# A round of one score tile and one expert pick: the second group's attention beside the first group's first picks

## The chip, the cores and the metric

The kernel runs on 8 cores of one Trainium2 chip. Each core has its own engines: TensorE (PE in the rows, PEld its weight loads), VectorE (DVE), ScalarE (ACT), GpSimd (POOL) and SyncE (SP, which here only issues transfers). The metric is device microseconds of the slowest core, the median of several runs.

## What is computed

One layer of an encoder for 512 tokens of width 1024: attention with two kinds of heads, a mixture of single-neuron experts (PEER) and a gated embedding. Cut to what matters here:

```python
n = rms_norm(h)
qf, kf, vf, f_logit, qd, kd, vd = split(n @ w_in)
o_f = softmax(qf kf + forget terms, causal) @ vf             # 8 "fox" heads
o_d = (softmax1 - lam * softmax2) @ vd                       # 8 differential heads, then a norm
h += concat(o_f, o_d) @ w_out
# PEER: 8 heads, 16 experts a head, of 128 x 128 experts
n = rms_norm(h)
q = (n @ w_query).reshape(tokens, 8, 2, 128)
s = einsum('thcd,hckd->thck', q, sub_keys)
top_s, top_i = top_k(s, 16)                                  # for each of the two halves
best_s, pos = top_k(top_s[:, :, 0, :, None] + top_s[:, :, 1, None, :], 16)
idx = top_i's pair at pos;  g = softmax(best_s)
act = gelu(einsum('td,thkd->thk', n, expert_in[idx])) * g
h += einsum('thk,thkd->td', act, expert_out[idx])
h += sigmoid(rms_norm(h) @ w_gate) * (p @ w_ple)
```

## The kernel before

Each core owns 64 tokens, in two **groups** of 32. All 512 tokens' keys and values are projected on every core, in 16 **units** (4 of values for differential heads, 8 of keys, 4 of values for fox heads), each with one 512 KB block of weights. SP brings the blocks into a ring of 3 raw buffers (`w_raw`); ACT makes the high part of a block (`high_part`, L947) and POOL or DVE the low part (`low_part`, L494) into a ring of 5, and PE multiplies high and low parts (L582 to L593). Key units also need squares and an inverse norm on ACT (L1013, L1019, L1021).

The attention of a group is 6 **score tiles**: 4 of head pairs and 2 of four fox heads each. A tile is a product with the keys on PE (`tile_scores`, L656 or L665), the maximum on DVE (`score_max`, L1327), the exponentials on ACT (`weights`, L1026), a diagonal of inverse sums on DVE (`weight_diag`, L1347), the turning of the weights on PE (`turn_weights`, L681), a copy on DVE (`weights_out`, L1355) and the product with the values on PE (`times_values`, L705). The first group's tiles are 0 to 5 and run between the key units; the second group's are 6 to 11.

After a group's tiles come its output product (`project_diff` and `project_fox`, L724), the residual (`lift`), its norm (`own_columns`, `own_mean`, `own_norm`), and the tokens' copy to four quarters of the partitions (`copy_tokens`, L813). A **query step** `query_step(k)` (L724 with `w_query`) makes the queries of four heads for one group's 32 tokens in 64 matmuls; `query_scores(k)` (L798) scores them with the two halves' 128 sub-keys; `choose(k)` on DVE (L1490 to L1528) finds the 16 best experts. Choices 0 and 1 are the first group's, 2 and 3 the second's: 64 **picks** in all, 16 from each choice, 32 for each group.

A pick j is one gather: POOL issues it (L532), and it brings for 128 rows (32 tokens by 4 heads) an expert's input and output vector, 128 x 2048 numbers, 1.05 MB, into one of 6 **slots**. Two slots are the `first_ring`; four are the `late_ring`, which lies where `w_o`, the weights of the output product, lay. So a gather into the late ring waits for `h_ps`, the end of the second group's output product. With the rows there, DVE makes the dot products (`expert_dot`, L1544), ACT the gelu (`activate`, L1104), DVE spreads it into a matrix (`expert_spread`, L1554), and PE sums up the output vectors (8 matmuls, L928). That sum frees the slot (semaphore `summed`). In DVE's order the spread of pick j-1 stands behind the dot of pick j.

The order of each engine's work is written out by hand, one program per engine. Around the change it is: units and first group's tiles; output, norm, queries and choice of the first group (`choose(0)`), with gathers 0 and 1 issued as soon as the units are done; all six tiles of the second group; its output and norm; then 64 picks, with the steps of choices 1 to 3 beside picks at places given by small tables: `QUERY_AT = {1: 3, 2: 6, 3: 10}`, `CHOOSE_AT = {7: 1, 16: 2, 24: 3}` (pick: choice), `COPY_AT`. A choice stands whole behind a dot. SP brings `w_query` in four parts, the second when a count of units is projected (L466), and the weights of the last stage (`w_p`, `w_g`) when the second group's attention is done.

## Time and profile before

| what | us |
|---|---|
| median of 3 runs | 432.92 (432.47 to 433.35) |
| profiled execution, its own time | 429.82 |
| its span, core 2, the slowest | 427.7 |
| spans of the eight cores | 419.7 to 427.7 |
| PE busy, core 2 | 274.7 (64%) |
| DVE busy | 200.4 (47%) |
| POOL busy | 120.9 (28%) |
| ACT busy | 102.4 (24%) |
| bytes moved, core 2 | 104.39 MB, mean 244 GB/s |

No engine is busy for more than two thirds of the span, and the mean rate of the transfers is far from the highest seen in any slice of it; so the shares over the whole span say little. The page's slices show stages: up to about 150 us PE is 0.9 busy and more, and from about 200 us the transfers move 310 to 346 GB/s in most slices, 67.11 MB of them on POOL's queue, the gathers. Between lies a stretch with neither. Rows are read by stretch, then, and the chain that ends each stretch is followed by the bracket at a row's end: the idle time of that engine ahead of the instruction, and what ended it. PE's granted clock is told as a share of 2.4 GHz: 0.50 is its lower level, 1.2 GHz.

### The profile page before, as it was taken

What the parts mean: (1) busy time and instruction counts of PE and PEld (TensorE: products, weight loads), DVE (VectorE), ACT (ScalarE), POOL (GpSimd) and SP (SyncE); (2) the same over time, 40 slices, a digit from 0 to 9 for tenths busy, and PEclk for the clock granted to TensorE, in tenths of its full rate; (3) what the DMA queues carried; (4) which work ended last, traced back from release to release, by engine and by line L of the source; (5) the groups of instructions that cost most, each with busy time, mean ns of one, the idle gap of its engine ahead of it and who ended that gap; (6) DMA issues with size and microseconds to landing.
All of it is one profiled execution on the core that took longest, in us unless ns stands there. A gap on an engine that the chain in (4) does not pass through costs nothing.

```text
span 427.7 us, 5152 instructions; the slowest of 8 cores (419.7 to 427.7 us)
## 1 busy us (share of the span) xinstructions
PE 274.7 (64%) x1952; PEld 156.2 (37%) x1952; DVE 200.4 (47%) x531; ACT 102.4 (24%) x235; POOL 120.9 (28%) x102
## 2 busy tenths in 40 slices
PE   5999998999797977875166175373243433333655
PEld 2777586877565544562023032010000100000222
DVE  1773456432222192233123835876944544544453
ACT  4660155555500111112000211311201400000014
POOL 3002449536500010004111023334143443433310
PEclk9999999999999895558576758555555555555599
DMA  6969899431066019508999856979999999999980
GB/s 187 268 151 327 254 316 340 168 98 51 0 196 198 2 50 319 222 0 244 327 337 339 333 198 221 341 254 334 329 310 316 336 346 342 346 338 342 341 314 25
DMA packets 20393, 104.39 MB, mean 244 GB/s; under 512 B 3417, under 2 KB 4329, under 8 KB 11666
## 3 DMA queue, kind: packets, MB, share of 16 engines
q0 software_dynamic: 9360, 67.11, 45.6%
q1 hardware_dynamic: 11010, 36.96, 27.1%
q8 instruction: 15, 0.25, 0.2%
q14 instruction: 8, 0.07, 0.1%
HBM read 103.79 MB, written 0.28 MB: 243 GB/s over the span
## 4 chain that ended last, share of the span: by engine, by line
PE 42%; DMA 31%; DVE 15%; issue 8%; ACT 3%; POOL 1%; SPq 0%; DVEq 0%; POOLq 0%
DMA late_ring<-in_experts,idx 18%; DMA first_ring<-in_experts,idx 9%; PE banks L724 7%; PE banks L928 4%; PE banks L582 3%; PE banks L584 3%; PE banks L583 3%; PE banks L589 3%; PE banks L593 2%; PE banks L590 2%; DMA x_sb<-in_x 2%; PE banks L681 2%; PE banks L705 2%; PE banks L602 2%; DMA w_raw<-in_w_blocks 2%
## 5 line engine op out<-in xcount | busy, mean ns | idle before, releaser
L928 PE MATMUL banks<-late_ring,spread 128*32 128x256 f32 x336 | 42.3, 593 | 70.7 <-DVE spread L1554 70.6
L532 POOL DMA_INDIRECT late_ring<-in_experts,idx x41 | 44.9, 1096 | 118.9 <-PE banks L928 79.3
L1544 DVE CUSTOM_DVE_ANT_0 late_ring<-x_dup,late_ring 128x1024 f32<-128x1024 f32 x42 | 51.4, 1224 | 54.5 <-DMA late_ring<-in_experts,idx 54.5
L928 PE MATMUL banks<-first_ring,spread 128*32 128x256 f32 x176 | 22.5, 601 | 54.2 <-DVE spread L1554 54.1
L532 POOL DMA_INDIRECT first_ring<-in_experts,idx x22 | 24.2, 1098 | 97.6 <-PE banks L928 56.7
L928 PEld LDWEIGHTS banks<-late_ring,spread 128*32 128x32 f32 x336 | 8.3, 135 | 102.4 <-DVE spread L1554 100.9
L1104 ACT ACTIVATE act_z<-z 128x1 f32<-128x1 f32 x64 | 12.5, 202 | 124.7 <-DVE z L1544 124.7
L1544 DVE CUSTOM_DVE_ANT_0 first_ring<-x_dup,first_ring 128x1024 f32<-128x1024 f32 x22 | 26.8, 1222 | 24.4 <-DMA first_ring<-in_experts,idx 24.4
L494 POOL TENSOR_TENSOR w_lo<-w_raw,w_hi 128x1024 fp32r<-128x1024 f32 x12 | 28.6, 2388 | 20.8 <-ACT w_hi L947 20.8
L589 PE MATMUL banks<-w_hi,nT 128*128 128x512 f32 x64 | 28.1, 440 | 5.7 <-POOL w_lo L494 3.2
L928 PEld LDWEIGHTS banks<-first_ring,spread 128*32 128x32 f32 x176 | 4.3, 136 | 69.3 <-DVE spread L1554 68.6
L1554 DVE TENSOR_SCALAR spread<-con,act_z,g_all 128x32 f32<-128x32 f32 x64 | 19.0, 297 | 19.1 <-ACT act_z L1104 19.1
L582 PE MATMUL banks<-nT,w_hi 128*128 128x512 f32 x64 | 26.9, 421 | 0.0
L590 PE MATMUL banks<-w_lo,nT 128*128 128x512 f32 x64 | 26.1, 407 | 0.0
L593 PE MATMUL banks<-w_hi,nT 128*128 128x512 f32 x64 | 26.0, 406 | 0.0
L584 PE MATMUL banks<-nT,w_lo 128*128 128x512 f32 x64 | 25.1, 392 | 0.0
L583 PE MATMUL banks<-nT,w_hi 128*128 128x512 f32 x64 | 25.0, 390 | 0.0
L724 PE MATMUL banks<-w_query,n2T 128*32 128x256 f32 x256 | 20.4, 488 | 2.5 <-issue 2.5
L947 ACT CAST w_hi<-w_raw 128x1024 fp32r<-128x1024 f32 x16 | 16.7, 1045 | 19.9 <-DMA w_raw<-in_w_blocks 19.9
L512 POOL TENSOR_TENSOR k_lo<-k_sq,k_hi 128x512 fp32r<-128x512 f32 x8 | 11.0, 1375 | 26.8 <-ACT k_hi L1013 26.8
L589 PEld LDWEIGHTS banks<-w_hi,nT 128*128 128x128 f32 x64 | 12.5, 196 | 11.4 <-POOL w_lo L494 4.0
L1026 ACT ACTIVATE p_sb<-p_sb,small 128x256 f32<-128x256 f32 (+1 forms) x12 | 7.4, 616 | 34.6 <-DVE small L1332 34.6
(203 smaller groups left out, 450.7 us busy)
## 6 DMA issues: line engine op xcount, KB each, us to landing
w_raw<-in_w_blocks SPq DMA_DIRECT2D x16, 512.0 KB, 8.3
w_query<-in_w_query SPq DMA_DIRECT2D x4, 2048.0 KB, 11.0
wq_sb<-in_w_q SPq DMA_DIRECT2D x4, 1024.0 KB, 14.1
w_o<-in_w_out SPq DMA_DIRECT2D x1, 4096.0 KB, 21.2
w_g<-in_w_gate SPq DMA_DIRECT2D x1, 4096.0 KB
x_sb<-in_x SPq DMA_DIRECT2D x3, 512.0 KB, 9.3
rel_bias<-rel_rows SPq DMA_DIRECT2D x4, 256.0 KB
sk<-in_sub_keys SPq DMA_DIRECT2D x1, 1024.0 KB, 14.3
```

Source lines behind the costliest of these rows:

```text
L494: nc.gpsimd.tensor_tensor(w_part(1, b), w_raw[:, b % RAW_RING, :], w_part(0, b).bitcast(F32), ALU.subtract).then_inc(lo_made, 1)
L532: nc.gpsimd.indirect_dma_start(out=gathered_rows(j, 0, 2 * D), out_offset=None, in_=experts, in_offset=bass.IndirectOffsetOnAxis(ap=idx[:, ...
L582: nc.tensor.matmul(in_halves(own), hi, n_h, start=first, stop=False)
L583: nc.tensor.matmul(in_halves(own), hi, n_l, start=False, stop=False)
L584: t = nc.tensor.matmul(in_halves(own), lo, n_h, start=False, stop=last)
L589: nc.tensor.matmul(own, n_h, hi, start=first, stop=False)
L590: nc.tensor.matmul(own, n_h, lo, start=False, stop=False)
L593: t = nc.tensor.matmul(own, n_l, hi, start=False, stop=last)
L724: t = nc.tensor.matmul(banks[quarter(r), bank, at_col:at_col + width], stationary(c), weight(c, r), start=(c == first), stop=(c == last))
L928: t = nc.tensor.matmul(banks[quarter(r), Y_BANKS[j // GROUP_PICKS], 0:QUARTER_D], spread[:, j % 2, :], gathered_rows(j, D + r * QUARTER_D, ...
L1544: nc.vector.tensor_tensor_reduce(out=rows_in, in0=x_dup[j // GROUP_PICKS][:], in1=rows_in, scale=1.0, scalar=0.0, op0=ALU.mult, op1=ALU.ad ...
L1554: nc.vector.tensor_scalar(spread[:, j % 2, :], ident4, act_z[:, j:j + 1], g_all[:, j:j + 1], ALU.mult, ALU.mult).then_inc(spread_ready, 1)
```

## The change

The change moves work, and computes the same.

1. **Slots.** `place_of(j)`: the first 8 picks alternate between the two slots of the first ring; from pick 8 on, the picks go round all six. So the late ring is first used by pick 8 (it was pick 2), and the wait for `h_ps` stands there.
2. **Rounds.** Six rounds, r = 0 to 5, take the place of the second group's tiles as a block. A round holds the parts of the score tiles (tile 6 + r's product with the values, later tiles' scores and weights ahead of it), the dot of pick r, the spread and the sum of pick r - 1. In rounds 4 and 5 the query step of choice 1 and its turning are added.
3. **Beside picks 6 to 15.** The fox tiles' value products, the output product and norm of the second group come at picks 6 to 9 (`FOX_AT`, `OUT_AT`, `TURN_AT`); query steps 2 and 3 at picks 11 and 15. `choose` becomes a generator in four parts, one part a pick, from picks 7, 15 and 20.
4. **Before the first choice.** In the last two units the query product, its turning and scores stand later (the scores ahead of the last chunk), and the first score tile behind the last unit; the first choice is taken in parts with the norm, maxima and diagonals of tiles 6 and 7 between them.
5. **Key stage.** A table, `BESIDE`, makes the high and low parts of the weight blocks one or two key steps earlier; SP loads two blocks ahead of its wait for `q_ps` in place of one.

```diff
+FIRST_PICKS = 4 * FIRST_RING
...
+AHEAD_PICKS = GROUP_TILES
...
-        QUERY_AT = {1: 3, 2: 6, 3: 10}
-        CHOOSE_AT = {7: 1, 16: 2, 24: 3}
-        COPY_AT = (14, 18)
+        QUERY_AT = {2: 11, 3: 15}
+        CHOOSE_FROM = {1: 7, 2: 15, 3: 20}
+        FOX_AT, OUT_AT, TURN_AT = 6, 7, 8
+        BESIDE = {0: (8,), 1: (9,), 2: (10, 11), 3: (12,), 4: (13,), 5: (14,), 6: (15,)}
...
+        def place_of(j):
+
+            return j % FIRST_RING if j < FIRST_PICKS else (j - FIRST_PICKS + FIRST_RING) % RING
...
# SP
-                load_block(K_BLOCK + 3)
+                for b in range(K_BLOCK + 3, K_BLOCK + SPLIT_RING):
+                    load_block(b)
                 sp.wait_ge(q_ps, 1)
-                load_block(K_BLOCK + 4)
                 sp.dma_start(w_o[:], w_out.rearrange("(c p) n -> p c n", p=P)).then_inc(wo_in, 16)
...
# POOL
-                    if j == FIRST_RING:
+                    if j == FIRST_PICKS:
                         pool.wait_ge(h_ps, GROUPS)
-                    if j >= RING:
-                        pool.wait_ge(summed, j - RING + 1)
+                    if pick_before(j) is not None:
+                        pool.wait_ge(summed, pick_before(j) + 1)
...
# PE
+                for r in range(GROUP_TILES):
+                    s = GROUP_TILES + r
+                    if pair_of(s) is not None:
+                        times_values(s)
+                    if s + 3 < S_TILES:
+                        tile_scores(s + 3)
+                    if s + 2 < S_TILES:
+                        turn_weights(s + 2)
+                    if r == PAIRS:
+                        query_step(1)
+                        sub_means(1)
+                    if r == PAIRS + 1:
+                        turn_query(1)
+                    if r:
+                        sum_pick(r - 1)
+                sum_pick(AHEAD_PICKS - 1)
...
# ACT, key steps
                     if n < 2 * PAIRS:
                         key_squares(n)
-                    if K_BLOCK + 3 + n < BLOCKS:
-                        high_part(K_BLOCK + 3 + n)
+                    for b in BESIDE.get(n, ()):
+                        high_part(b)
                     if 1 <= n <= PAIRS:
                         weights(n - 1)
...
# DVE
+                for r in range(AHEAD_PICKS):
+                    s = GROUP_TILES + r
+                    if s + 2 < S_TILES:
+                        score_max(s + 2)
+                    weights_out(s)
+                    if s + 2 < S_TILES:
+                        weight_diag(s + 2)
+                    if r == PAIRS + 1:
+                        diff_out(1)
+                    expert_dot(r)
+                    if r == 0:
+                        expert_weights(0)
+                    else:
+                        expert_spread(r - 1)
+                expert_spread(AHEAD_PICKS - 1)
...
+                for j in range(AHEAD_PICKS, PICKS):
...
                     expert_dot(j)
-                    if 0 < j < PICKS - 1:
+                    if AHEAD_PICKS < j < PICKS - 1:
                         expert_spread(j - 1)
-                    if j in CHOOSE_AT:
-                        choose(CHOOSE_AT[j])
...
+                    for k, at_pick in CHOOSE_FROM.items():
+                        if j == at_pick:
+                            choices[k] = choose(k)
+                        if at_pick <= j < at_pick + CHOOSE_PARTS:
+                            next(choices[k], None)
```

Two places show how the order moves. On ACT in the key stage (L947 before and L985 after is the cast of a weight block, and `raw_in0` says that the block in buffer 0 of the raw ring has come; `p_sb` is a row of exponentials of the first tile; `k_ri` a key unit's inverse norm) it is before:

```order
L1013 ACTIVATE k_sq<-banks 128x512 [waits k_mean,proj_done]
L1013 ACTIVATE k_hi<-banks 128x512
L947 CAST w_hi_72<-w_raw 128x1024 [waits proj_done,raw_in2]
L1026 ACTIVATE p_sb,total<-p_sb,small 128x256 [waits s_shift]
L1019 ACTIVATE k_ri<-banks,small 128x512 [waits k_ready,k_mean]
L1021 ACTIVATE k_ri<-k_ri 128x512 [waits k_ln]
L1013 ACTIVATE k_sq<-banks 128x512 [waits k_mean,proj_done]
L1013 ACTIVATE k_hi<-banks 128x512
L947 CAST w_hi_72<-w_raw 128x1024 [waits proj_done,raw_in0]
```

and now:

```order
L1058 ACTIVATE k_ri<-banks,small 128x512 [waits k_mean]
L1060 ACTIVATE k_ri<-k_ri 128x512 [waits k_ln]
L1052 ACTIVATE k_sq<-banks 128x512 [waits k_mean,proj_done]
L1052 ACTIVATE k_hi<-banks 128x512
L985 CAST w_hi_72<-w_raw 128x1024 [waits proj_done,raw_in0]
L1065 ACTIVATE p_sb,total<-p_sb,small 128x256 [waits s_shift]
L1058 ACTIVATE k_ri<-banks,small 128x512 [waits k_ready,k_mean]
L1060 ACTIVATE k_ri<-k_ri 128x512 [waits k_ln]
```

The cast of the block in buffer 0 stood behind the third key step's squares, and now stands behind the second's, ahead of the first tile's exponentials.

On DVE, where the rounds are (L1544 before and L1600 after is the dot of a pick, L1554 and L1610 the spread, `gathered2` says that the slot numbered 2 is filled), the first picks stood before:

```order
L1544 ISA first_ring,z<-x_dup_131,first_ring 128x1024 [waits gathered0,dup_out]
L1544 ISA z 128x1
L1544 ISA first_ring,z<-x_dup_131,first_ring 128x1024 [waits gathered1]
L1544 ISA z 128x1
L1554 TENSOR_SCALAR spread<-con,act_z,g_all 128x32 [waits g_step,act_ready]
L1544 ISA late_ring,z<-x_dup_131,late_ring 128x1024 [waits gathered2]
L1544 ISA z 128x1
L1554 TENSOR_SCALAR spread<-con,act_z,g_all 128x32 [waits g_step,act_ready]
```

and now, the third round's dot and spread and the fourth round:

```order
L1600 ISA first_ring,z<-x_dup_131,first_ring 128x1024 [waits gathered0]
L1600 ISA z 128x1
L1610 TENSOR_SCALAR spread<-con,act_z,g_all 128x32 [waits g_step,act_ready]
L1378 ISA p_sb,small<-banks,f_mask 128x512 [waits mask_in,pT_done,s_done]
L1378 ISA small 128x1
L1383 TENSOR_SCALAR small<-small 128x1 [waits s_max]
L1406 COPY pT<-banks 128x256 [waits o_done,pT_done]
L1390 RECIPROCAL inv<-total 128x1 [waits p_ready]
L1394 TENSOR_SCALAR p_sb<-p_sb,inv 128x512 [waits t_inv]
L1600 ISA first_ring,z<-x_dup_131,first_ring 128x1024 [waits gathered1]
L1600 ISA z 128x1
L1610 TENSOR_SCALAR spread<-con,act_z,g_all 128x32 [waits summed,g_step,act_ready]
```

The dots of the first picks stood together behind the second group's tiles, with the third to sixth in the late ring; now a score tile's instructions stand ahead of each dot, and dots 2 and 3 read the first ring's two slots again. The spread stands behind the next dot in both.

And on POOL, the first gathers, before:

```order
L532 DMA first_ring<-in_experts,idx 128x2048 [waits proj_done,idx_ready]
L532 DMA first_ring<-in_experts,idx 128x2048 [waits idx_ready]
L532 DMA late_ring<-in_experts,idx 128x2048 [waits h_ps]
L532 DMA late_ring<-in_experts,idx 128x2048 x3
L532 DMA first_ring<-in_experts,idx 128x2048 [waits summed] x2
```

and now:

```order
L549 DMA first_ring<-in_experts,idx 128x2048 [waits proj_done,idx_ready]
L549 DMA first_ring<-in_experts,idx 128x2048 [waits idx_ready]
L549 DMA first_ring<-in_experts,idx 128x2048 [waits summed] x6
L549 DMA late_ring<-in_experts,idx 128x2048 [waits h_ps,idx_ready]
L549 DMA late_ring<-in_experts,idx 128x2048 x3
```

Gathers 2 to 7 wait for a sum each (`summed`), and the wait for `h_ps` stands at the ninth gather, where it stood at the third.

## Rows read from the trace of the kernel before

**Rows 1.** Windows, core 2: busy time (count) by engine, clock, DMA share, GB/s.

```profile
core 2: us, PE busy (x) PEld busy (x) DVE busy (x) ACT busy (x) POOL busy (x), PEclk, DMA share, GB/s
157.00:198.00 41.00, 32.04 (x251) 21.14 (x249) 13.43 (x46) 5.84 (x15) 2.24 (x3) 0.58 0.53 181
198.00:230.00 32.00, 11.69 (x130) 5.07 (x134) 10.86 (x24) 4.38 (x14) 9.05 (x9) 0.67 0.98 328
230.00:270.00 40.00, 23.15 (x248) 9.55 (x246) 21.99 (x67) 7.13 (x22) 10.10 (x9) 0.67 0.74 267
270.00:300.00 30.00, 12.35 (x80) 2.81 (x76) 22.61 (x82) 6.38 (x16) 10.61 (x10) 0.50 0.90 308
300.00:320.00 20.00, 7.13 (x56) 1.41 (x56) 14.89 (x44) 3.10 (x10) 6.04 (x6) 0.50 0.94 321
320.00:400.00 80.00, 28.60 (x210) 5.83 (x204) 37.55 (x80) 9.89 (x32) 29.82 (x26) 0.50 0.99 339
```

**Rows 2.** Line L1544, 320 to 400: ns min/median/max, first and last start.

```profile
L1544 DVE CUSTOM_DVE_ANT_0 late_ring<-x_dup,late_ring x18: 1224/1225/1274, 321.2 to 399.5; 128x1024 f32<-128x1024 f32 x18
L1544 DVE CUSTOM_DVE_ANT_0 first_ring<-x_dup,first_ring x8: 1216/1224/1226, 335.0 to 393.6; 128x1024 f32<-128x1024 f32 x8
```

**Rows 3.** Timeline, ACT, key stage: start, duration, engine, line, operation, [idle before, releaser].

```profile
67.36 0.51 ACT L1026 ACTIVATE p_sb<-p_sb,small 128x256 f32<-128x256 f32 x1 [0.43 <-DVE small L1332]
...
68.56 0.69 ACT L1019 ACTIVATE k_ri<-banks,small 128x512 f32<-128x512 f32 x1 [0.60 <-PE banks L637]
...
74.31 1.05 ACT L947 CAST w_hi<-w_raw 128x1024 fp32r<-128x1024 f32 x1 [1.47 <-DMA w_raw<-in_w_blocks]
```

**Rows 4.** Timeline, SP, key stage: the load of the output weights.

```profile
51.74 0.53 SPq L455 DMA_DIRECT2D w_o<-in_w_out  x1
```

**Rows 5.** Line L589 (PE), 112 to 120: idle before it, us and times.

```profile
  POOL w_lo L494: 3.2, 2
```

**Rows 6.** Timeline, first choice to the late ring's first gather.

```profile
139.53 5.35 PE L724 MATMUL banks<-w_query,n2T 128*32 128x256 f32 x64 [2.46 <-issue]
...
147.89 1.45 PE L813 MATMUL banks<-n_sb,con 32*128 32x256 f32 x4
...
148.02 0.49 DVE L1490 MAX8 v<-banks 128x8 f32<-128x128 f32 x2 [9.90 <-PE banks L798]
...
157.66 1.11 POOL L532 DMA_INDIRECT first_ring<-in_experts,idx  x1 [39.96 <-DVE idx L1469]
...
157.67 1.28 DVE L1189 COPY v_f<-banks 128x512 f32<-128x512 f32 x2
...
197.81 0.93 POOL L532 DMA_INDIRECT late_ring<-in_experts,idx  x1 [37.79 <-PE banks L724]
```

**Rows 7.** Timeline, DVE: maxima and a diagonal of second group's tiles.

```profile
165.07 0.69 DVE L1327 CUSTOM_DVE_ANT_0 p_sb<-banks,rel_bias 128x512 f32<-128x512 f32 x1 [3.94 <-PE banks L656]
...
166.06 0.31 DVE L1347 TENSOR_SCALAR diag<-con,inv,small 128x64 f32<-128x64 f32 x1
...
170.31 0.69 DVE L1327 CUSTOM_DVE_ANT_0 p_sb<-banks,rel_bias 128x512 f32<-128x512 f32 x1 [3.60 <-PE banks L656]
...
176.38 0.69 DVE L1327 CUSTOM_DVE_ANT_0 p_sb<-banks,f_mask 128x512 f32<-128x512 f32 x1 [4.43 <-PE banks L665]
```

**Rows 8.** Timeline of one pick: dot and next issue; a table load.

```profile
295.47 1.22 DVE L1544 CUSTOM_DVE_ANT_0 first_ring<-x_dup,first_ring 128x1024 f32<-128x1024 f32 x1 [2.22 <-DMA first_ring<-in_experts,idx]
...
298.35 0.94 POOL L532 DMA_INDIRECT late_ring<-in_experts,idx  x1 [2.72 <-PE banks L928]
...
302.60 1.28 ACT L1104 ACT_TABLE_LOAD   x1
```

**Rows 9.** Line L532 (POOL), issues from 235 to 270: time to landing.

```profile
DMA to landing us min/median/max: 5.6/6.6/7.6
```

**Rows 10.** Timeline, DVE: first and last instruction of the second choice.

```profile
236.29 0.48 DVE L1490 MAX8 v<-scores 128x8 f32<-128x128 f32 x2
...
244.39 0.18 DVE L1469 SCALAR_TENSOR_TENSOR idx<-key 128x16 uint32<-128x16 f32 x1
```

## What the change will do to the time

> **What bounds the kernel now.** I read the clock and span of every core first (core 2 is the slowest, 427.7 us; the profiled execution took 429.82 us, the median of the runs is 432.92 us, so I work out the change of core 2's span and add it to 432.92), then the stretches of core 2 in order, since the shares of busy time mix stages with different limits.
>
> From 320 to 400 us the DMA engines are 0.99 busy at 339 GB/s while PE is busy 28.6 of 80 us [rows 1]; 26 dots start there [rows 2], so a pick takes 80/26 = 3.08 us, which is what its 1.05 MB of expert rows need at that rate. The picks are a DMA stage, and no engine bounds them. Before it there is a stage in which the DMA engines have little to do: gathers 0 and 1 go out at about 158 us, and the third, the first into the late ring, only at 197.81, after 37.79 us in which POOL waited for PE's `w_out` product (L724), the end of the second group's attention [rows 6]. That stage is bound by a chain of score tiles. Between 198 and 320 us the gathers run, but at 328, 267, 308 and 321 GB/s [rows 1], less than the 339 that they could have. Against 339 these four stretches lose 1.0 + 8.5 + 2.7 + 1.1 = 13.3 us (a stretch's length times one minus the ratio of the rates). Most of it lies where the choices of the next 16 picks stand whole on DVE: the second choice runs from 236.29 to 244.57 without a dot [rows 10], 8.3 us.
>
> So the change can gain in two places: picks done before the late ring opens, and the 13.3 us lost behind that point. What it costs is time before the opening.
>
> **The key stage: +5.9 us at the start of the first choice.** The diff splits weight blocks earlier. On ACT the cast of block 9 (buffer 0 of the raw ring) now stands ahead of the first tile's exponentials (`weights(0)`, L1026 before) and of the second key unit's inverse norm (L1019). Before, these ran at 67.36 and 68.56, and the cast waited 1.47 us for its block until 74.31 [rows 3]. The block cannot come earlier: it is queued on SP behind the 4 MB of `w_o`, issued at 51.74 [rows 4], and the new order of SP's loads leaves that as it was. So the cast now holds ACT until 74.31 + 1.05 = 75.36, and the exponentials start there instead of at 67.36: +8.0 us, with DVE's diagonal, PE's turning of the tile and the next key units queued behind. The earlier splits give back the two waits for a low part at the end of the stage, 3.2 us [rows 5]: +4.8. This passes on in full to the query product: SP issues the second half of `w_query` when a unit of the projection is done, and the product starts when it lands (at 139.53, after 2.46 us of waiting [rows 6]), now at 144.3. From there to the first choice it was 148.02 - 139.53 = 8.5 us; one more chunk of the last unit and a projection order that puts more between make it about 9.6 by counting PE's rows. The first choice starts at 148.02 + 4.8 + 1.1 = 153.9: **+5.9 us**. Bounds: +8 if nothing is given back, and -2.2 if ACT does not wait (rival B).
>
> **From the first choice to the opening of the late ring: +28.8 us.** Before it took 197.81 - 148.02 = 49.8 us [rows 6]. After, six rounds stand there, each with a score tile, a dot, the spread of the pick before and its sum, and only the two first slots hold gathers. DVE has `expert_spread(r-1)` behind `expert_dot(r)`. So the sum of pick r frees a slot, the gather of r+2 goes out into it, the dot of r+2 waits for it, the spread of r+1 stands behind that dot, and the sum of r+1 behind the spread. When gather r+2 goes out, gather r+1 has landed already (its dot came before the spread of r): one transfer is in flight at a time, though there are two slots. One link of this chain is the wait for a lone gather, 5.6 us from issue to landing at the shortest [rows 9], and the way from the dot's start to the next issue, 298.35 - 295.47 = 2.88 us at half clock [rows 8]: 8.5 us. A score tile's own round was 170.31 - 165.07 = 5.2 us for a pair and 6.1 us for the fox tiles [rows 7], so the tiles fit beside the link and set nothing; so does the query product that comes in the fifth round, 64 matmuls, 5.35 us [rows 6].
>
> - Lead-in, to the end of the first sum: the choice as before, 9.6 (148.02 to 157.66, [rows 6]); a maximum and a diagonal for two tiles put inside it, 2 x 1.3 (165.07 to 166.37, [rows 7]); the two copies of v_f, 1.3 [rows 6]; two pair rounds, 10.5; dot, spread and sum, 2.6 (2.88 less the 0.3 us from the sum's end to the issue): 26.7. The two copies of the tokens on PE, 1.45 each [rows 6], now stand between the first score tiles and hold the second maximum: 29.6. I take 30, bounds 26 (rounds at full clock; the granted clock of 157 to 198 us was mostly half) and 32.
> - Four links, sum 0 to sum 4: 4 x 8.5 = 34. Bounds by the median landing of the same stretch, 6.6: 38, and below by rival C.
> - Tail: the seventh gather lands 5.6 + 0.3 after sum 4, the eighth 3.1 behind it, and the spread of pick 6 stands behind the dot of pick 7; dot, spread and sum 2.6; half of a `w_out` product 2.7 (half of the 64 matmuls of the same shape, [rows 6]); the issue 0.3: 14.6.
>
> Together 78.6, against 49.8: **+28.8 us**; the late ring opens at about 232.5. The Trainium skill ("DMA: Bandwidth & Descriptors", section "Anatomy of one DMA — SWDGE (gpsimd) path") gives such a transfer some 2.0 us plus its bytes at 436 GB/s, an estimate of 4.4 us for 1.05 MB; by it the link is 7.3 and the forecast 6 us lower. The shortest landing of this trace is 1.2 us longer than that, and the measurement decides.
>
> **Six picks fewer behind the opening: -18.5 us.** Before, 62 gathers followed the opening, now 56: 6 x 3.08. The loads that start with the end of attention (`w_p`, `w_g`) stand as close to the opening as before, so their share is the same in both.
>
> **What was lost behind the opening: -10 us.** The choices come in four parts of at most about 3 us each, a pick apart; the query products stand apart from them. Six slots hold 6 x 3.08 - 8.5 = 10 us of cover, more than one part or one query product of 5.35 us. Of 13.3 us I leave 3.3 for the new work beside picks 6 to 10 (half the output product, norm, own queries). Bounds: 0 and -13.3.
>
> ACT now loads a table twice in most rounds, 1.28 us each [rows 8]: 2.56 us, exponentials 0.9 and gelu 0.2 make 3.7 us. That lies beside the 5.6 us of the gather's landing and costs nothing; without that cover it would be 2.6 us a round.
>
> Sum: 5.9 + 28.8 - 18.5 - 10 = **+6.2 us**, a span of 433.9 us, and by the median **439.1 us** (+1.4%).
>
> **The rivals.**
> - B, the key stage does not slip: something other than the cast of block 9 held the exponentials, or their delay is taken up by slack further on, and the earlier splits do what they are meant to. Against it stands the 74.31 of the block's arrival; for it, that no row shows how much slack the key units after it have. The choice then comes 2.2 us earlier than before: 439.1 - 8.1 = 431.0 us, a little faster.
> - C, the other side, faster: the gather's landing is hidden in the rounds, which run at the pace of the fox tiles, 6.1 us, as the plan of "a tile beside a pick" wants. It needs a landing of 6.1 - 2.9 = 3.2 us or two gathers in flight. From that point the four links cost 24.4, not 34: 439.1 - 9.6 = 429.5 us. Against it: no gather landed in under 5.6 us [rows 9], and the order on DVE. The Trainium skill ("ScalarE: Activation LUTs", section "What ACT_TABLE_LOAD costs") adds a drain of 1.38 us to a load of 1.28 us and would make ACT's round 6.4 us; by it case C stands at 431 us, and case A is as it was.
> - D, the later stretch gains nothing: the moved work (output, norm, queries beside picks 6 to 15, two more queries) lets the ring run empty as the whole choices did. 439.1 + 10 = 449.1 us. For it: the sums stand behind that work on PE at half clock. Against: no single piece is over 5.4 us.
>
> **How the numbers follow.** The forecast (A) 60%, B 12%, C 10%, D 13%, other mixtures 5%. A's own range, from its bounds (lead-in -4 to +2, links +4, key stage +2, later -3.3 to +4), is 433 to 446. For 8 in 10 I go from 430.5, which takes in B, to 447.5, which leaves C and most of D out. A difference of 0.2% (432.1 to 433.8) is about what a measurement of this kernel can tell from no change. Faster: C, most of B: 0.18. Same: the edges of A and B: 0.07. Slower: 0.75.
>
> **What would show it.** The trace after should show: ACT's cast of a weight block waiting for DMA until about 74 us, directly ahead of the exponentials; no wait for `w_lo` at the end of the key stage; the first choice near 154 us; dots 2 to 6 on DVE about 8.5 us apart, each after some 6 us of waiting for `first_ring`; DMA low until the first gather into `late_ring` at about 233 us; from there about 335 GB/s with no stretch like 230 to 270. I am wrong if the exponentials start near 67 us (B), if the six dots are 6 us apart (C), or if the rate behind the opening stays near 310 GB/s (D).

## The result, and the profile after

The changed kernel took 448.63 us (median of 4 runs, 446.08 to 454.32), the kernel of before 432.7 on the same chip: 1.035 times as long, with an interval of 1.030 to 1.040. Forecast were 439.1 us and a range to 447.5: right in the sign, too small by more than half, and the time lies 1 us above the range. On a second chip the same two kernels took 442.3 and 429.4 us (1.033, 1.028 to 1.038). One of the four runs, 454.32, shows two cores at a clock of 0.67 to 0.68 where the others had 0.71 and more; here and below the ratios leave such runs out.

The profiled execution took 446.08 us; its slowest core is core 4 (444.2 us). I read core 2, which was the slowest before (427.7) and now spans 443.0: +15.3 us, where +6.2 was worked out. Line numbers are those of the changed kernel: L985 is the cast of a block, L1065 the exponentials, L1600 the dot, L1610 the spread, L866 the sum, L549 the gather.

ACT in the key stage, answering to [rows 3] (start, duration, engine, line, operation, idle before and its releaser):

```profile
75.34 1.04 ACT L985 CAST w_hi<-w_raw 128x1024 fp32r<-128x1024 f32 x1 [4.90 <-DMA w_raw<-in_w_blocks]
...
76.29 0.50 ACT L1065 ACTIVATE p_sb<-p_sb,small 128x256 f32<-128x256 f32 x1
```

The cast of block 9 now waits 4.90 us for its block, ahead of the exponentials, which start at 76.29 (67.36 before; 75.36 forecast). The query product and the first choice, answering to [rows 6]:

```profile
144.38 3.66 PE L741 MATMUL banks<-w_query,n2T 128*32 128x256 f32 x64
...
152.57 0.50 DVE L1540 MAX8 v<-banks 128x8 f32<-128x128 f32 x2 [9.91 <-PE banks L813]
```

They stood at 139.53 and 148.02: the choice comes 4.6 us later (5.9 forecast). From there gathers 2 to 8, on POOL:

```profile
183.57 0.94 POOL L549 DMA_INDIRECT first_ring<-in_experts,idx  x1 [26.14 <-PE banks L866]
192.00 0.94 POOL L549 DMA_INDIRECT first_ring<-in_experts,idx  x1 [7.50 <-PE banks L866]
200.79 0.94 POOL L549 DMA_INDIRECT first_ring<-in_experts,idx  x1 [7.85 <-PE banks L866]
210.19 0.94 POOL L549 DMA_INDIRECT first_ring<-in_experts,idx  x1 [8.46 <-PE banks L866]
218.41 0.94 POOL L549 DMA_INDIRECT first_ring<-in_experts,idx  x1 [7.28 <-PE banks L866]
219.65 0.94 POOL L549 DMA_INDIRECT first_ring<-in_experts,idx  x1 [0.30 <-issue]
237.27 0.94 POOL L549 DMA_INDIRECT late_ring<-in_experts,idx  x1 [16.69 <-PE banks L741]
```

Gathers 2 to 6 leave 8.2 to 9.4 us apart, and the late ring opens at 237.27 (197.81 before). On DVE, dot 2, spread 1, and the dots of picks 6 and 7:

```profile
189.56 1.23 DVE L1600 CUSTOM_DVE_ANT_0 first_ring<-x_dup,first_ring 128x1024 f32<-128x1024 f32 x1 [6.70 <-DMA first_ring<-in_experts,idx]
...
190.71 0.30 DVE L1610 TENSOR_SCALAR spread<-con,act_z,g_all 128x32 f32<-128x32 f32 x1
...
225.78 1.23 DVE L1600 CUSTOM_DVE_ANT_0 first_ring<-x_dup,first_ring 128x1024 f32<-128x1024 f32 x1 [8.46 <-DMA first_ring<-in_experts,idx]
...
230.50 1.23 DVE L1600 CUSTOM_DVE_ANT_0 first_ring<-x_dup,first_ring 128x1024 f32<-128x1024 f32 x1 [3.28 <-DMA first_ring<-in_experts,idx]
```

The spread of pick 1 follows the dot of pick 2 within 1.15 us, and that dot had waited 6.70 us for its gather: the chain that was forecast. The four lone gathers of this stretch (issued from 183 to 211 us), answering to [rows 9]:

```profile
DMA to landing us min/median/max: 5.3/5.9/6.6
```

Behind the opening, windows of core 2 answering to [rows 1] (columns as there):

```profile
198.00:237.00 39.00, 19.95 (x252) 10.01 (x252) 9.45 (x22) 6.70 (x14) 3.75 (x4) 0.68 0.54 168
237.00:270.00 33.00, 7.29 (x56) 2.78 (x60) 15.44 (x54) 7.12 (x13) 8.71 (x9) 0.54 0.99 335
270.00:300.00 30.00, 16.80 (x212) 7.14 (x204) 18.98 (x61) 7.89 (x20) 7.64 (x7) 0.73 0.78 261
300.00:320.00 20.00, 11.98 (x68) 3.39 (x64) 18.04 (x64) 5.34 (x13) 7.80 (x7) 0.50 0.95 304
320.00:340.00 20.00, 7.05 (x60) 1.27 (x56) 9.41 (x21) 1.42 (x7) 9.01 (x8) 0.50 0.98 313
340.00:400.00 60.00, 21.93 (x160) 4.75 (x164) 28.31 (x61) 8.68 (x26) 22.93 (x19) 0.50 0.99 335
```

From 198 to 237 the transfers stand at 168 GB/s: the chain, and behind it the last two gathers and the first of the last stage's loads. The first 33 us behind the opening run at 335 GB/s; 270 to 300 us is as poor as 230 to 270 us was before. Against 339 GB/s the four stretches from 237 to 340 lose 0.4 + 6.9 + 2.1 + 1.5 = 10.9 us; before it was 13.3. DVE's waits at the spread (us in total, times) say where engines hold each other:

```profile
L1610 DVE TENSOR_SCALAR spread<-con,act_z,g_all x64: 292/298/302, 178.5 to 432.9; 128x32 f32<-128x32 f32 x64
...
  ACT act_z L1143: 13.8, 5
```

The longest of the five is that of spread 11. PE's query product for choice 2, ACT's copy of its queries, and the spread, which waits for the gelu behind that copy:

```profile
267.95 4.85 PE L741 MATMUL banks<-w_query,n2T 128*32 128x256 f32 x64
...
272.88 0.47 ACT L1117 ACTIVATE q_own<-banks,small 128x256 f32<-128x256 f32 x1 [8.23 <-PE banks L741]
...
274.90 0.30 DVE L1610 TENSOR_SCALAR spread<-con,act_z,g_all 128x32 f32<-128x32 f32 x1 [6.72 <-ACT act_z L1143]
```

The sum of pick 11, and with it a slot, waits for this spread. Gathers 15 to 17 on POOL:

```profile
264.35 1.21 POOL L549 DMA_INDIRECT late_ring<-in_experts,idx  x1 [7.53 <-PE banks L866]
268.98 0.94 POOL L549 DMA_INDIRECT late_ring<-in_experts,idx  x1 [3.42 <-PE banks L866]
...
276.20 1.28 POOL L549 DMA_INDIRECT late_ring<-in_experts,idx  x1 [6.28 <-PE banks L866]
```

### The profile page after: what moved, and what is told of

It is laid out like the page before. It is cut to its first block, busy times and chain, and to the rows that moved or that the text cites. A ratio compares the mean times of both kernels' runs of the same rounds, so it can differ in the third digit from the quotient of the medians.

```text
span 444.2 us, 5166 instructions; the slowest of 8 cores (436.6 to 444.2 us)
## 1 busy us (share of the span) xinstructions
PE 277.9 (63%) x1952; PEld 157.4 (35%) x1952; DVE 199.9 (45%) x531; ACT 117.7 (26%) x247; POOL 119.8 (27%) x102
## 4 chain that ended last, share of the span: by engine, by line
DMA 39%; PE 35%; DVE 14%; issue 8%; ACT 2%; SPq 1%; POOL 1%; DVEq 0%; POOLq 0%
DMA late_ring<-in_experts,idx 20%; DMA first_ring<-in_experts,idx 9%; DMA w_raw<-in_w_blocks 9%; PE banks L741 5%; PE banks L866 5%; PE banks L606 3%; PE banks L610 3%; PE banks L607 3%; PE banks L599 2%; PE banks L601 2%; PE banks L600 2%; DVE late_ring L1600 2%; DVE spread L1610 2%; DMA rel_rows<-rel_sb 2%; PE banks L828 1%
## 5 line engine op out<-in xcount | busy, mean ns | idle before, releaser
L866 PE MATMUL banks<-late_ring,spread 128*32 128x256 f32 x304 | 38.0, 589 | 71.7 <-DVE spread L1610 71.7
L1600 DVE CUSTOM_DVE_ANT_0 late_ring<-x_dup,late_ring 128x1024 f32<-128x1024 f32 x38 | 46.4, 1222 | 47.1 <-DMA late_ring<-in_experts,idx 46.7
L866 PE MATMUL banks<-first_ring,spread 128*32 128x256 f32 x208 | 26.1, 597 | 64.6 <-DVE spread L1610 64.5
L549 POOL DMA_INDIRECT late_ring<-in_experts,idx x37 | 39.6, 1069 | 95.8 <-PE banks L866 78.8
L549 POOL DMA_INDIRECT first_ring<-in_experts,idx x26 | 29.6, 1139 | 130.3 <-PE banks L866 95.5
L1600 DVE CUSTOM_DVE_ANT_0 first_ring<-x_dup,first_ring 128x1024 f32<-128x1024 f32 x26 | 31.8, 1222 | 50.5 <-DMA first_ring<-in_experts,idx 50.3
L866 PEld LDWEIGHTS banks<-late_ring,spread 128*32 128x32 f32 x304 | 7.5, 134 | 99.5 <-DVE spread L1610 98.6
L512 POOL TENSOR_TENSOR w_lo<-w_raw,w_hi 128x1024 fp32r<-128x1024 f32 x12 | 28.5, 2386 | 35.0 <-ACT w_hi L985 35.0
L866 PEld LDWEIGHTS banks<-first_ring,spread 128*32 128x32 f32 x208 | 5.2, 136 | 80.3 <-DVE spread L1610 79.3
L599 PE MATMUL banks<-nT,w_hi 128*128 128x512 f32 x64 | 28.4, 444 | 0.0
L1610 DVE TENSOR_SCALAR spread<-con,act_z,g_all 128x32 f32<-128x32 f32 x64 | 19.0, 297 | 16.3 <-ACT act_z L1143 16.2
L600 PE MATMUL banks<-nT,w_hi 128*128 128x512 f32 x64 | 26.0, 407 | 0.0
L985 ACT CAST w_hi<-w_raw 128x1024 fp32r<-128x1024 f32 x16 | 16.6, 1046 | 30.2 <-DMA w_raw<-in_w_blocks 30.2
L741 PE MATMUL banks<-w_query,n2T 128*32 128x256 f32 x256 | 19.3, 468 | 0.0
L698 PE MATMUL banks<-diag,p_sb 128*128 128x64 f32 x48 | 10.3, 379 | 9.6 <-DVE diag L1398 9.6
L698 PEld LDWEIGHTS banks<-diag,p_sb 128*128 128x128 f32 x48 | 10.2, 295 | 14.6 <-DVE diag L1398 7.9
```

The lines of the kernel that those rows point to most:

```text
L512: nc.gpsimd.tensor_tensor(w_part(1, b), w_raw[:, b % RAW_RING, :], w_part(0, b).bitcast(F32), ALU.subtract).then_inc(lo_made, 1)
L549: nc.gpsimd.indirect_dma_start(out=gathered_rows(j, 0, 2 * D), out_offset=None, in_=experts, in_offset=bass.IndirectOffsetOnAxis(ap=idx[:, ...
L599: nc.tensor.matmul(in_halves(own), hi, n_h, start=first, stop=False)
L600: nc.tensor.matmul(in_halves(own), hi, n_l, start=False, stop=False)
L741: t = nc.tensor.matmul(banks[quarter(r), bank, at_col:at_col + width], stationary(c), weight(c, r), start=(c == first), stop=(c == last))
L866: t = nc.tensor.matmul(banks[quarter(r), Y_BANKS[j // GROUP_PICKS], 0:QUARTER_D], spread[:, j % 2, :], gathered_rows(j, D + r * QUARTER_D, ...
```

## The experiments

Before and each variant were timed in turn on one chip; ratios are to the kernel of before on that chip (429 to 433 us), and the changed kernel's own ratio is 1.033 to 1.035. It did not run on the chips of e1 to e3, e13 and e14, so a gain against it is there a difference of two ratios.

**One edit of the changed kernel undone or altered.**

*e1_old_keys.* The key stage as before.

```diff
-                    for b in BESIDE.get(n, ()):
-                        high_part(b)
+                    if K_BLOCK + 3 + n < BLOCKS:
+                        high_part(K_BLOCK + 3 + n)
```

(and the same on POOL, with ACT's first early cast and SP's loads back in the old order). 

> The changed kernel with the key stage of before (weight blocks split, and loaded by SP, in the old order); all else as changed. Theory (the cast of block 9 ahead of the first tile's exponentials holds ACT and all that follows): the exponentials start near 67 us instead of 77, the first choice near 148 instead of 155, the late ring opens 7 to 8 us earlier, and the time falls from 448.6 to about 441 us. Rival (the slip is taken up by slack in the later key units or by the landing of the second half of w_query): the first choice moves by less than 2 us and the time stays above 446 us.

437.56 us, 1.021 (1.018 to 1.024): some 5 us less than the change, where 7 to 8 were expected. Its core 2, exponentials on ACT, first choice on DVE, opening on POOL (one line further down here):

```profile
66.72 0.51 ACT L1065 ACTIVATE p_sb<-p_sb,small 128x256 f32<-128x256 f32 x1 [0.43 <-DVE small L1383]
...
147.22 0.50 DVE L1540 MAX8 v<-banks 128x8 f32<-128x128 f32 x2 [10.82 <-PE banks L814]
...
230.64 0.94 POOL L550 DMA_INDIRECT late_ring<-in_experts,idx  x1 [15.43 <-PE banks L742]
```

The exponentials are back at 67, 9.6 us earlier; the choice comes 5.4 us and the opening 6.6 us earlier. The theory holds, and some 5 us are left at the end.

*e2_spread_first.* The swap on DVE.

```diff
-                    expert_dot(r)
-                    if r == 0:
-                        expert_weights(0)
-                    else:
-                        expert_spread(r - 1)
+                    if r:
+                        expert_spread(r - 1)
+                    expert_dot(r)
+                    if r == 0:
+                        expert_weights(0)
```

> The changed kernel with one swap on DVE in the six rounds: the spread of pick r-1 ahead of the dot of pick r. Theory (the rounds are a chain of lone gathers because the spread stands behind the next dot): two gathers are in flight, the rounds run at a score tile's pace of 5.2 to 6.1 us in place of 8.2, the late ring opens 8 to 10 us earlier, time about 440 us. Rival (the two slots and the landing set the pace, the order of spread and dot doesn't matter): rounds stay at 8 us, time 448 us.

432.41 us, 1.008 (1.006 to 1.011): 10 us less. Gathers 2 to 8 of its core 2 on POOL:

```profile
182.94 0.94 POOL L549 DMA_INDIRECT first_ring<-in_experts,idx  x1 [26.18 <-PE banks L866]
188.43 0.94 POOL L549 DMA_INDIRECT first_ring<-in_experts,idx  x1 [4.56 <-PE banks L866]
195.36 0.94 POOL L549 DMA_INDIRECT first_ring<-in_experts,idx  x1 [6.00 <-PE banks L866]
201.33 1.99 POOL L549 DMA_INDIRECT first_ring<-in_experts,idx  x1 [5.03 <-PE banks L866]
208.45 1.50 POOL L549 DMA_INDIRECT first_ring<-in_experts,idx  x1 [5.13 <-PE banks L866]
211.40 0.94 POOL L549 DMA_INDIRECT first_ring<-in_experts,idx  x1 [1.45 <-PE banks L866]
224.93 0.94 POOL L549 DMA_INDIRECT late_ring<-in_experts,idx  x1 [12.59 <-PE banks L741]
```

Gathers 2 to 6 are 6.4 us apart on average (8.7 in the changed kernel), and the way from gather 2 to the opening is 42.0 us, not 53.7. The order of two instructions on one engine made the chain: with the same two slots and the same transfers it is gone.

*e3_spaced.* Query steps and choices further apart.

```diff
-        QUERY_AT = {2: 11, 3: 15}
-        CHOOSE_FROM = {1: 7, 2: 15, 3: 20}
+        QUERY_AT = {2: 15, 3: 20}
+        CHOOSE_FROM = {1: 7, 2: 19, 3: 24}
...
-        COPY_AT = (22, 24)
+        COPY_AT = (23, 26)
```

> The changed kernel with query steps 2 and 3 at picks 15 and 20 (11 and 15), choices 2 and 3 from picks 19 and 24 (15 and 20), token copies at 23 and 26. Theory (the 12.7 us that the transfers lose behind the opening are lost where query products, norm and choice parts are crowded into picks 7 to 16): 262 GB/s of 270 to 300 us rises above 300, time 3 to 5 us less, about 444.5 us. Rival (the loss comes with each piece wherever it stands, since a query product holds ACT's gelu and PE's sums): the low stretch moves later, time within 1.5 us of 448.6.

436.33 us, 1.016 (1.010 to 1.021): 7 us less than the change, more than expected. On its core 2 the poor stretch went from 261 to 315 GB/s:

```profile
270.00:300.00 30.00, 17.84 (x208) 7.61 (x204) 15.23 (x48) 2.96 (x12) 9.78 (x9) 0.77 0.97 315
```

*e9_query_behind.* On ACT, the copies of queries behind a gelu. PE's query products stay where they were; their turning and scores come a pick later.

```diff
-        QUERY_AT = {2: 11, 3: 15}
+        QUERY_AT = {2: 10, 3: 14}
...
-                        if j == at_pick:
-                            query_out(k)
...
                     activate(j)
+                    for k, at_pick in QUERY_AT.items():
+                        if j == at_pick + 2:
+                            query_out(k)
```

> The changed kernel with query steps 2 and 3 a pick earlier on PE's order (at once behind the sum of picks 10 and 14, which is where they stand now, ahead of the sums of 11 and 15) but with ACT's copies of queries, turned queries and scores each behind the gelu of a later pick, not ahead of the gelu of the same pick. Theory 1 (the loss behind the opening is the gelu held back by the query copy: spreads 11 and 15 wait 7.9 and 4.3 us for ACT): both waits fall under 3 us and the time falls 4 to 7 us, ratio to before about 1.02. Theory 2 (PE's query product itself, ahead of the sums, and DVE's norm and choice parts at picks 7 to 10 hold the ring): ratio stays within 0.004 of 1.033.

436.73 us, 1.017 (1.009 to 1.026). The waits of the spreads on its core 2:

```profile
L1610 DVE TENSOR_SCALAR spread<-con,act_z,g_all x64: 291/298/313, 180.1 to 424.6; 128x32 f32<-128x32 f32 x64
...
  ACT act_z L1143: 3.4, 4
```

13.8 us of waiting for the gelu became 3.4, with the query products at the same picks, and the time fell by some 6 us: theory 1. From the opening to the end its eight cores took 196 to 201 us; on the same chip the changed kernel's took 201 to 205.

*e14_whole_choices.* Each choice whole again, at its first pick, with its softmax and weights as soon behind it as before.

```diff
-                            choices[k] = choose(k)
-                        if at_pick <= j < at_pick + CHOOSE_PARTS:
-                            next(choices[k], None)
-                        if j == at_pick + CHOOSE_PARTS + 1:
+                            for _ in choose(k):
+                                pass
+                        if j == at_pick + 2:
                             expert_weights(k)
```

> The changed kernel with choices 1 to 3 whole, as before, at the first of the four picks (7, 15, 20). The prediction's step (choices in parts give back most of what the transfers lost behind the opening) says 5 us or more slower, ratio to before 1.045 or more. The rival (parts give little; the query copies ahead of the gelu and the nearness of the pieces were what cost, before and after) says within 0.004 of 1.033.

440.08 us, 1.022 (1.013 to 1.031): not 5 us slower. It is some 1% under the change, but the intervals overlap, so a gain is not shown. DVE around the opening, in the changed kernel:

```profile
236.94 0.48 DVE L1540 MAX8 v<-scores 128x8 f32<-128x128 f32 x2
...
248.13 1.23 DVE L1600 CUSTOM_DVE_ANT_0 late_ring<-x_dup,late_ring 128x1024 f32<-128x1024 f32 x1 [10.19 <-DMA late_ring<-in_experts,idx]
...
253.01 1.21 DVE L1600 CUSTOM_DVE_ANT_0 late_ring<-x_dup,late_ring 128x1024 f32<-128x1024 f32 x1
```

and with whole choices:

```profile
230.02 0.48 DVE L1540 MAX8 v<-scores 128x8 f32<-128x128 f32 x2
...
242.05 1.23 DVE L1600 CUSTOM_DVE_ANT_0 late_ring<-x_dup,late_ring 128x1024 f32<-128x1024 f32 x1 [3.76 <-DMA late_ring<-in_experts,idx]
...
246.62 1.23 DVE L1600 CUSTOM_DVE_ANT_0 late_ring<-x_dup,late_ring 128x1024 f32<-128x1024 f32 x1 [1.04 <-DMA late_ring<-in_experts,idx]
```

In the changed kernel DVE stands idle for 10.19 us ahead of dot 8, until the first gather into the late ring has landed, and the other three parts of the choice come behind, between dots that are ready. The whole choice lies in that gap, and dot 8 waits only 3.76 us. That holds for choice 1; what the place of the other two does is not shown.

*e13_loads_later.* SP's late loads held until the output product is done.

```diff
                 sp.wait_ge(o_done, S_TILES)
+                sp.wait_ge(h_ps, GROUPS)
```

> The changed kernel with SP's loads of the last stage's weights held until the second group's output product is done (they went out 12 us before that, while gathers 6 and 7 were in flight). Theory (these loads share the transfers with gathers 6 and 7, and that is why the way from sum 4 to the opening of the late ring took 19.2 us and not 14.6): it takes 15 to 16 us, the ring opens 3 to 4 us earlier, and the time stays within 2 us, since the loads' bytes then stand behind the opening. Rival (something else holds gathers 6 and 7 or the sum behind them): the way stays at 18 us or more.

445.21 us, 1.037 (1.034 to 1.040). On cores 4 to 7 it took, from the issue of gather 6 to the opening, 15.5, 17.3, 16.0 and 18.2 us, against 17.6, 15.9, 19.2 and 16.6 in the changed kernel. The theory isn't borne out: the loads are not shown to be what makes this way long. The traces of all cores show something else. Of each two neighbours (cores 0 and 1, 2 and 3, 4 and 5, 6 and 7) the one whose gather 6 goes out later waits longer for it: from the issue to dot 6 the later ones took 7.1 to 8.0 us in the changed kernel and the earlier ones 5.2 to 5.9; with the loads held it was 7.1 to 7.6 and 5.3 to 5.4, and in e5 (the changed kernel again, next) 5.8 to 7.2 and 5.3 to 5.5. Core 2 is a later one. So the length goes with the neighbour's gathers; that these are the cause was not tried by an edit.

*e5_after_again.* The changed kernel on the second chip, as the base for these. 

> The changed kernel as it is, beside the kernel of before on the chip of this call, so that the single edits have their own base: ratio 1.035 by the first comparison; 1.025 to 1.045 if the spread of the cores' key stage (its block arrives at a different time on each) differs between chips.

 442.3 us, 1.033, as told above.

*e6_three.* e1, e2 and e3 together. 

> The changed kernel with the three edits of the first runs together: key stage of before, spread ahead of dot in the rounds, query steps and choices spaced. Theory (three separate costs: key slip, chain of lone gathers, crowding behind the opening): the gains add up, 6 + 11 + 7 us, to about 0.98 of before. Rival (they overlap: what opens earlier is lost again behind the opening): no better than the best of them, 1.0 of before or more.

425.63 us, 0.991 (0.987 to 0.994). The three edits alone took 1.2%, 2.4% and 1.7% of before off the 1.033, 5.3% in sum; together they take 4.2%. The gains add up but for a fifth, and the changed kernel without its three costs beats the kernel of before. But the spacing alone takes the kernel of before to 0.987 (e4, below), so the six rounds themselves are not shown to gain anything.

**Edits of the kernel of before.**

*e4_before_spaced.*

```diff
-        QUERY_AT = {1: 3, 2: 6, 3: 10}
+        QUERY_AT = {1: 3, 2: 11, 3: 19}
...
-        COPY_AT = (14, 18)
+        COPY_AT = (22, 26)
```

> The kernel of before with query steps 2 and 3 at picks 11 and 19 (6 and 10) and token copies at 22 and 26. Theory of crowding: the stretch of 230 to 270 us (267 GB/s) rises towards 310, time 3 to 5 us less, about 428.5 us. Rival (each piece costs wherever it stands): within 1 us of 432.7.

422.91 us, 0.987 (0.983 to 0.992). Its core 2, windows as in [rows 1]:

```profile
230.00:270.00 40.00, 18.02 (x194) 6.24 (x198) 29.74 (x90) 7.79 (x21) 13.62 (x12) 0.63 0.95 318
270.00:300.00 30.00, 17.80 (x150) 6.16 (x142) 20.69 (x66) 6.54 (x19) 6.76 (x8) 0.61 0.86 302
300.00:320.00 20.00, 8.38 (x62) 1.70 (x58) 9.98 (x26) 1.93 (x9) 9.94 (x9) 0.50 0.98 335
```

230 to 270 us went from 267 to 318 GB/s, with the whole choices where they were; from 198 to 320 us some 6.4 us are lost against 339 GB/s, not 13.3 (198 to 230 us stood at 335). So it was not the choices alone that emptied the ring there.

*e7_parts* (e4 and choices in four parts). 

> The kernel of before with spaced query steps (picks 11 and 19) and, in addition, choices 1 to 3 in four parts, a pick apart, as the change has them. If the whole choices on DVE are what empties the ring, 2 to 4 us less than with the spacing alone (0.987 of before), so 0.980; if the ring's six slots cover a whole choice, the same 0.987 within 0.003.

 421.89 us, 0.983 (0.980 to 0.987): 0.4% under e4 with intervals that overlap; a gain by the parts isn't shown.

*e8_late_split* (e4 and an earlier split from block 12 on, so that block 9 stays behind the exponentials).

```diff
+        BESIDE = {0: (7,), 1: (8,), 2: (9,), 3: (10,), 4: (11, 12), 5: (13,), 6: (14,), 7: (15,)}
```

> The kernel of before with spaced query steps and, in addition, only the last blocks split one key step earlier (from block 12 on), so that ACT never waits for block 9 ahead of the exponentials. Theory: the two waits of PE for a low part (3.2 us) go and all that follows comes 2 to 3 us earlier: 0.981 of before. Rival (the second half of w_query or another chain takes their place): 0.987 as with the spacing alone.

 421.07 us, 0.980 (0.975 to 0.984), as the theory had it, though its interval touches e4's. The traces bear it out: on the eight cores PE's wait for a low part fell from 3.1 to 3.2 us (e4) to 0.2 to 0.3, and the first choice starts at 139.0 to 144.7 us in place of 142.9 to 148.9.

*e10_best* (e4, e7 and e8). 

> The kernel of before with the three edits that helped it: query steps 2 and 3 spaced, choices 1 to 3 in parts, last blocks split a key step earlier. If they are independent: 0.987 for the spacing, 0.004 and 0.008 less for the others, 0.976 of before. If the earlier choice is given back in the later stretch: 0.980.

 418.58 us, 0.975 (0.970 to 0.980), what independent gains would give.

*e11_two_ahead.* e10, and two picks beside the tiles, the spread ahead of the next dot (on DVE; the sums on PE and the gelu on ACT go along).

```diff
+                    if s - DOTS_FROM - 1 in range(AHEAD_PICKS):
+                        expert_spread(s - DOTS_FROM - 1)
+                    if s - DOTS_FROM in range(AHEAD_PICKS):
+                        expert_dot(s - DOTS_FROM)
```

> The same, and two picks of the first group (not six) inside the second group's tiles: dots 0 and 1 beside tiles 9 and 10, so that gathers 2 and 3 go into the first slots while the last tiles run, and the late ring opens for pick 4. The idea of the change without its chain: no gather waits for another. Theory: the opening moves by the two sums, 2.2 us, two picks fewer stand behind it, 6.2 us: 4 us less, 0.967 of before. Rival (the table loads, 1.28 us each way, and the dots stand in the tiles' own chain): the opening moves by 5 us or more and nothing is gained.

415.30 us, 0.966 (0.962 to 0.971): 0.9% under e10, with intervals that just touch. Gathers 2 to 4 on its slowest core:

```profile
180.93 0.94 POOL L548 DMA_INDIRECT first_ring<-in_experts,idx  x1 [25.86 <-PE banks L868]
183.99 0.94 POOL L548 DMA_INDIRECT first_ring<-in_experts,idx  x1 [2.12 <-PE banks L868]
195.27 0.94 POOL L548 DMA_INDIRECT late_ring<-in_experts,idx  x1 [10.34 <-PE banks L740]
```

Gathers 2 and 3 leave while tiles still run, 3 us apart, and the late ring opens 14.3 us after gather 2. No dot among the tiles waits for either.

*e12_two_ahead_behind* (e11 and ACT's copies behind the gelu, as in e9). 

> The best so far (two picks ahead, spaced query steps, choices in parts, last blocks split earlier; 0.966 of before) with ACT's copies of queries, turned queries and scores behind the gelu of a later pick, as it helped the changed kernel. If the gelu held back by the query copy still empties the ring there (295 GB/s of 230 to 270 us): 2 to 4 us less, 0.960. If the spacing has already given the ring its cover: within 0.003 of 0.966.

 416.46 us, 0.966 (0.961 to 0.971): nothing more. The spreads' waits on core 2, in e11 and here:

```profile
  ACT act_z L1125: 16.2, 7
...
  ACT act_z L1125: 0.3, 1
```

16 us of waiting are gone and the ratio is the same: where the pieces stand apart, six slots cover them.

## Why the prediction was half right

**What bounds the kernel.** Right: the picks are transfers, time is won or lost ahead of the opening and in the stretch behind it; 340 to 400 us run at 335 GB/s (339 from 320 to 400 before).

**The key stage, +5.9 us.** Right, +4.6: exponentials 76.3 (75.4), query product 144.4 (144.3), choice 152.6 (153.9; the product took 3.66 us, 5.35 before). e1 shows the cause. Rival B is out.

**The rounds, +28.8 us.** The mechanism was right, and e2 shows it; rival C is out as long as the spread stands where it does. The lead-in was 30.7 us (152.57 to 183.27, the end of the first sum; 30 forecast). The links took (218.41 - 183.57) / 4 = 8.7 us (8.5). Mis-sized was the tail, from the end of sum 4 (218.11) to the opening: 19.2 us, not 14.6. Gather 6 was there after 7.4 us, not 5.6, gather 7 4.7 us behind it, not 3.1, and from dot 7 to the issue it was 6.8, not 5.6 (the half product took 3.60 us, not 2.7). Together +34.9 in place of +28.8. Core 2 is one of the long ones: from the issue of gather 6 to the opening the eight cores took 15.9 to 19.2 us (14.3 by the forecast's terms), and gather 6 was there after 5.2 to 5.9 us on the cores that were ahead of their neighbour. Why two gathers in a row take longer on the others isn't settled (e13).

By this the estimate of 4.4 us for a gather, worked out from the Trainium skill ("DMA: Bandwidth & Descriptors", section "Anatomy of one DMA — SWDGE (gpsimd) path"), stands below each of the four lone gathers of core 2: 5.3 to 6.6 us.

**Six picks fewer, -18.5, and -10 of lost transfer time.** Behind the opening core 2 took 443.0 - 237.27 = 205.7 us, 229.9 before: -24.2, where -28.5 was forecast. The step that failed is "What was lost behind the opening: -10 us": lost time went from 13.3 to 10.9 us, so 2.4 of the 10 came. The term's own bounds, 0 and -13.3, hold this; A's range took them in only as -3.3 to +4 around the -10. Six picks and these 2.4 leave 3.3 of the 24.2 us (18.5 + 2.4 + 3.3). I had the last stage's loads as close to the opening as before; the last one goes out at 225.96, 11.3 us ahead of it (2.6 before). Behind the opening core 2 moved 61.9 MB (301 GB/s over 205.7 us) where it was 69.7 (303 over 229.9): 7.7 less, and six gathers are 6.3, so some 1.4 MB of these loads no longer stand there. That this is worth the 3.3 us isn't shown: e13 put all of them back behind the opening, 64.5 MB on each core, and cores 4 to 7 took 201 to 207 us from there to the end, as they did in the changed kernel (203 to 207).

The failed step rested on a wrong reading of the profile: that DVE's whole choices alone empty the ring, since the poor stretch and the second choice lie together [rows 1, 10]. e4 lifted that stretch with the choices left whole, and e14 made them whole in the changed kernel and did not make it slower. What e9 shows instead is a wait that I didn't read: ACT's copy of the queries stands ahead of the gelu of the same pick, so a query product on PE (4.85 and 4.55 us behind the opening) holds gelu, spread, sum and the slot. It stood in the trace of before, where the spreads of core 2 waited 19.1 us for ACT in nine places, 6.03 of them at 259.05 us, behind a query product of 5.58 us and inside the poor stretch. With the pieces further apart less is lost (e3, e4), and then that order costs nothing (e12). I had put the norm, the first choice and both query products close together, beside picks 7 to 15: gathers 14 to 17 went out 4.6 to 8.5 us after the one before, where one needs 3.1 us, and the rate fell only then, 33 us behind the opening. Each piece is shorter than the 10 us of cover that I had counted. My reading is that they used up the same cover one after another; how much each of them used was not tried.

Rival D, "the later stretch gains nothing", had 13% and comes nearest: 2.4 of the 10 us came. That its 449.1 us all but meets the measured 448.63 is luck, since it has neither the longer rounds nor the 3.3 us. Two errors of the same sign, +6.1 in the rounds and +4.3 behind, less 1.3 in the key stage, make the 9.1 us by which core 2's span was missed.

**ACT's table loads.** No sign of a cost in the rounds, as forecast: most lie beside ACT's waits for the next dot. The drain that the Trainium skill ("ScalarE: Activation LUTs", section "What ACT_TABLE_LOAD costs") adds to a load isn't seen on either side of it: on core 2 a gelu ended at 191.03 us, a load began at 191.05 and took 1.28, and the exponentials began at 192.34.

## What to carry to other kernels

When work is put beside other work, write down, for each slot of a ring, the whole loop from "free" to "free" through every engine's order: here one instruction behind another made two slots act as one, and swapping them was worth 10 us. Before a poor stretch is put down to the largest piece that stands in it, read what the engine that frees the buffers waited for, instruction by instruction. Pieces that each fit the cover of a ring can still empty it when they follow closely on one another: space them, or put one where its engine waits anyway, as the whole first choice did in the wait for the ring's first load.

## What the runs showed of the hardware

On core 2 a lone gather of 128 rows of 8 KB took 5.3 to 6.6 us, and two issued 1.2 us apart landed 4.7 us after one another, though their bytes need 3.1 us each at 339 GB/s. The first of two such gathers took longer on the later of two neighbouring cores, 7.1 to 8.0 us against 5.2 to 5.9 in the changed kernel, and so in all twelve pairs of three traces.
